# Reading the expert matrices of a mixture-of-experts layer in transfers of 2 MB instead of 1 MB

## The chip, the cores and the metric

The kernel runs on one core of one Trainium2 chip. The metric is the device time of one execution in microseconds, the median of several runs. The engines are PE (TensorE, with its weight loads shown apart as PEld), DVE (VectorE), ACT (ScalarE), POOL (GpSimd) and SP (SyncE, which here only issues transfers). All transfers share the core's 16 DMA engines; those that SP issues stand in queue q1, those of ACT in q10, those of POOL in q0.

## What is computed

One decoder layer over 512 tokens of 1024 features in float32. First the token mixing: adaLN modulation, one input projection, sliding-window attention, a gated linear recurrence, an output projection and a LayerNorm. Then the channel mixing, to which the change belongs:

```python
u = x * (1.0 + scale2) + shift2
logits = t @ router_w + router_b              # 16 experts in 4 groups
# one group per token, then its 2 best experts, their scores made to sum to 1
h = silu(einsum('td,edf->tef', t, w_gate)) * einsum('td,edf->tef', t, w_up)
h = h * combine[..., None]
out = einsum('tef,efd->td', h, w_down)        # D = 1024, FF = 512
x = layer_norm(ALPHA * x + gate2 * out, ln2_g, ln2_b)
```

Each expert has three matrices of 2 MB: gate and up, 1024 x 512, and down, 512 x 1024. All 16 are read once, 100.7 MB in all.

## The kernel before, in words

**Phases.** Up to about 330 us the projections run, with weights that are split in two for exactness; then the output projection and the first LayerNorm, then the router, and from about 437 us the loop over the experts. The end gathers each token's two results, adds them and normalizes.

**Blocks.** The router sorts the (token, expert) pairs by expert and cuts each expert's pairs into blocks of 32 rows. With these inputs there are 40 blocks, of 1 to 5 per expert. The experts are worked in an order that is computed on the chip (`ORDER` in the table `ctrl`, with the first and last block and the number of further blocks of each position); expert 0, 1 and 2 take the first three positions. For a block `b`

- POOL gathers the 32 rows of u into `xring` (line 613), two blocks ahead,
- DVE transposes them to `xs` (line 1278),
- PE does gate and up in `gate_up` (line 1661): 64 matmuls over `k` of 0 to 7, each `k` an eighth of both matrices,
- ACT applies silu (line 877), DVE multiplies (line 1309) and transposes (line 1316) to `hT`,
- PE does `down` (line 1671) for block b after `gate_up` of block b + 1,
- DVE weighs the result into one of four tiles `ysb` (line 1331, `y_weighted`), and signals `y_ev`, for which PE's next `down` waits,
- ACT stores `ysb` to `y_d` in HBM with four transfers of 32 KB, one for each quarter of the columns (line 883, `y_store`), each of 32 rows of 1 KB.

`y_weighted` of block b waits until the stores of block b - 4 have landed (semaphores `y_st`), since it writes the same tile. DVE does in a row, for each block: columns of x for the next block, gate times up, the columns of h, then `y_weighted` of the block before.

**Matrices.** There are three slots, `wgu[slot][0]` (gate), `wgu[slot][1]` (up) and `wdn[slot]` (down), used in turn by the positions. The gate of slot 0 has two places: `wg_first` for position 0 and `wg0_later` from position 3 on, which is free earlier, so that gate is read ahead. SP issues all reads, on one queue. Positions 0, 1 and 2 are read while the output projection and the router run; position 1 goes to memory that the output projection frees piece by piece (semaphore `wo_used`). For each later position, `refill` (lines 542 to 550) waits until PE has done the last `gate_up` of the slot's old expert (`gu_ps`), issues gate and up, waits for its last `down` (`d_ps`) and issues down.

Before the change every matrix is read in two halves. In `piece` (line 498) the half of gate or up is the `k` of 0 to 3 or 4 to 7; with `(p k)` on the rows of the matrix, a partition's share of the matrix is 16 KB in one run of HBM, and the half's 8 KB:

```python
def piece(e, slot, m, half):
    ks = slice(4 * half, 4 * half + 4)
    sp.dma_start(wgu[slot][m][:, ks, :], (wg_v, wu_v)[m][e][:, ks, :]).then_inc(gu_in[slot][half], 16)
```

The semaphore `gu_in[slot][half]` counts gate's and up's landing of one half together. PE waits for half 0 ahead of `k` = 0 and for half 1 ahead of `k` = 4 of an expert's first block:

```python
if landed is not None and k % 4 == 0:
    pe.wait_ge(gu_in[slot][k // 4], landed)
```

`warm()` lets PE run two matmuls on expert 0's gate ahead of the loop.

**The tail.** When all blocks' stores but the last four have landed (those stay in `ysb`), POOL gathers each token's rows of `y_d` (line 646), and PE adds them with matmuls (lines 1707 and 1715). DVE and ACT normalize, SP stores the output.

Of the kernel before, what the change touches and what calls it, by code (L numbers as in the profile page):

```python
# [17 lines left out]
P = 128  # L18
# [53 lines left out]
NSLOTS = 3  # L72

# [40 lines left out]
def hybrid_layer(nc, x, c, ada_w, ada_b, w_in, attn_sink, rel_bias, conv_w, conv_b, lru_wa, lru_ba,  # L114
# [12 lines left out]
    with ctx:  # L127
# [183 lines left out]
        wgu, wdn = [], []  # L311
# [92 lines left out]
        wd_v = moe_w_down[0].rearrange("e (p a c) n -> e p a c n", p=P, c=2)  # L404
# [3 lines left out]
        def load_gate_up(sp, e, slot, half):  # L408
            ks = slice(4 * half, 4 * half + 4)
            for m, v in enumerate((wg_v, wu_v)):  # L410
                sp.dma_start(wgu[slot][m][:, ks, :], v[e][:, ks, :]).then_inc(gu_in[slot][half], 16)

        def load_down(sp, e, slot):
            for half in range(2):
                sp.dma_start(wdn[slot][:, 2 * half:2 * half + 2, :], wd_v[e][:, half, :, :]).then_inc(dn_in[slot], 16)
# [3 lines left out]
        def _(sp):  # L419
# [71 lines left out]
            for half in range(2):  # L491
                ks = slice(4 * half, 4 * half + 4)
                sp.dma_start(wg_first[:, ks, :], wg_v[0][:, ks, :]).then_inc(gu_in[0][half], 16)
                sp.dma_start(wgu[0][1][:, ks, :], wu_v[0][:, ks, :]).then_inc(gu_in[0][half], 16)
# [3 lines left out]
            def piece(e, slot, m, half):  # L498
                ks = slice(4 * half, 4 * half + 4)
                sp.dma_start(wgu[slot][m][:, ks, :], (wg_v, wu_v)[m][e][:, ks, :]).then_inc(gu_in[slot][half], 16)  # L500

            for m in range(2):
                for half in range(2):
                    sp.wait_ge(S["wo_used"], 2 * m + half + 1)
                    piece(1, 1, m, half)
            for half in range(2):
                sp.wait_ge(S["wo_used"], 5 + half)
                sp.dma_start(wdn[1][:, 2 * half:2 * half + 2, :], wd_v[1][:, half, :, :]).then_inc(dn_in[1], 16)
# [6 lines left out]
            for half in range(2):  # L515
                piece(2, 2, 0, half)
# [4 lines left out]
            for half in range(2):  # L521
                piece(2, 2, 1, half)
# [13 lines left out]
            for half in range(2):  # L536
                piece(e, 0, 0, half)
# [4 lines left out]
            def refill(e, slot, last):  # L542

                sp.wait_ge(S["gu_ps"], last + 1)
                for half in range(2):
                    if slot > 0:
                        piece(e, slot, 0, half)
                    piece(e, slot, 1, half)
# [1191 lines left out]
```

## Time and profile before

| | |
|---|---|
| median of 3 runs | 709.27 us (705.72 to 710.53) |
| span of the profiled execution | 699.3 us |
| instructions | 15619 |
| PE / PEld busy | 637.4 us (91%) / 429.8 us (61%) |
| DVE / ACT / POOL busy | 386.4 / 221.7 / 77.5 us |
| DMA | 83070 packets, 188.20 MB, 269 GB/s over the span |

The span goes from the first to the last instruction that the profiler saw. The time of a run also holds the start and the end around it; the profiled execution has no device time of its own beside its span, so the median stands for it, 10.0 us over the span. A busy PE is not PE at its peak, since matmuls are pipelined. A DMA share can come out a little over 1, since it adds the packets' own times. A packet in the queue rows is one piece, or one of the small completions with which each of the 16 engines reports a transfer's end.

### The profile page before, as it was taken

Reading aid. Unit: us, or ns where it says so; the run is one execution under the profiler, and the core shown is the slowest. Engines: PE = TensorE matmul, PEld = TensorE weight load, DVE = VectorE, ACT = ScalarE, POOL = GpSimd, SP = SyncE. Lnnn points to the kernel's source line nnn. Section 1 sums busy time; section 2 is a strip of 40 time slices with the busy share of each in tenths; the row PEclk is TensorE's granted clock in tenths of the full one; section 3 lists DMA queues with packets and bytes.
Section 4 is the critical chain, followed back from the end, with each engine's and each line's share of the span. In section 5 each row is a group of like instructions: output and inputs, shape, how many; then the busy total and the mean of one; then the engine's idle time right before and its main releaser. Section 6 shows DMA issues by size and latency. Waiting matters only on the chain.

```text
span 699.3 us, 15619 instructions
## 1 busy us (share of the span) xinstructions
PE 637.4 (91%) x6021; PEld 429.8 (61%) x6022; DVE 386.4 (55%) x769; ACT 221.7 (32%) x452; POOL 77.5 (11%) x135
## 2 busy tenths in 40 slices
PE   4789999998899999999999974779999999999984
PEld 0367665676677677777778853445555555656563
DVE  0283544365689897548585548654343343333456
ACT  0252543374865655545450052000000000000121
POOL 0050001030000000000000001112221122211310
PEclk9899999999999999999999985999999999999997
DMA  9989866556242233222379797799999999999972
GB/s 328 376 284 304 294 236 240 182 216 199 61 120 61 60 92 91 73 79 60 122 244 424 284 389 284 292 407 419 365 421 418 420 418 420 419 419 419 419 285 121
DMA packets 83070, 188.20 MB, mean 269 GB/s; under 512 B 7084, under 2 KB 59404, under 8 KB 67672
## 3 DMA queue, kind: packets, MB, share of 16 engines
q1 hardware_dynamic: 67808, 148.72, 56.6%
q0 software_dynamic: 7184, 31.74, 12.3%
q10 hardware_dynamic: 8040, 7.23, 3.0%
q8 instruction: 24, 0.39, 0.2%
q14 instruction: 14, 0.11, 0.0%
HBM read 174.12 MB, written 13.54 MB: 268 GB/s over the span
## 4 chain that ended last, share of the span: by engine, by line
PE 69%; DVE 10%; DMA 9%; ACT 5%; issue 4%; SPq 2%; ACTq 0%; DVEq 0%; PEldq 0%
PE psum L1661 18%; PE psum L1671 8%; PE psum L1461 8%; PE psum L1462 7%; PE psum L1463 7%; DMA wd<-in_moe_w_down_dram 4%; DMA ada<-in_ada_w_dram 3%; PE psum L1418 2%; PE psum L1582 2%; PE psum L1584 2%; PE psum L1583 2%; DMA raw<-in_w_in_dram 2%; PE psum L1707 2%; PE psum L1504 2%; PE psum L1532 1%
## 5 line engine op out<-in xcount | busy, mean ns | idle before, releaser
L1661 PE MATMUL psum<-wu,xs 128*32 128x256 f32 x1280 | 148.8, 383 | 3.8 <-issue 3.8
L1461 PE MATMUL psum<-uh,whi 128*128 128x512 f32 x336 | 137.6, 410 | 1.2 <-DVE wlo L952 1.2
L1462 PE MATMUL psum<-ul,whi 128*128 128x512 f32 x336 | 131.2, 391 | 0.0
L1463 PE MATMUL psum<-uh,wlo 128*128 128x512 f32 x336 | 131.1, 390 | 0.0
L1661 PE MATMUL psum<-wg,xs 128*32 128x256 f32 x864 | 99.1, 380 | 6.4 <-issue 4.0
L952 DVE TENSOR_TENSOR wlo<-raw,whi 128x1024 fp32r<-128x1024 f32 x42 | 51.3, 1223 | 68.5 <-ACT whi L685 68.3
L1278 DVE STREAM_TRANSPOSE xs<-xring 128x256 f32<-128x256 f32 x40 | 26.3, 657 | 106.1 <-PE psum L1661 106.1
L877 ACT ACTIVATE hsil<-psum 64x256 f32<-64x256 f32 x40 | 15.1, 377 | 218.1 <-PE psum L1661 218.1
L1661 PEld LDWEIGHTS psum<-wg,xs 128*32 128x32 f32 x864 | 51.5, 110 | 47.8 <-issue 18.8
L1671 PE MATMUL psum<-wd,hT 128*32 128x256 f32 x1280 | 78.5, 381 | 2.3 <-DMA wd<-in_moe_w_down_dram 2.3
L1461 PEld LDWEIGHTS psum<-uh,whi 128*128 128x128 f32 x336 | 63.2, 188 | 21.9 <-issue 7.4
L1661 PEld LDWEIGHTS psum<-wu,xs 128*32 128x32 f32 x1280 | 71.8, 110 | 7.2 <-issue 6.4
L1462 PEld LDWEIGHTS psum<-ul,whi 128*128 128x128 f32 x336 | 63.3, 188 | 13.8 <-issue 1.9
L1463 PEld LDWEIGHTS psum<-uh,wlo 128*128 128x128 f32 x336 | 63.2, 188 | 13.6
L1671 PEld LDWEIGHTS psum<-wd,hT 128*32 128x32 f32 x1280 | 44.7, 110 | 27.9 <-issue 2.9
L685 ACT ACTIVATE whi<-raw 128x1024 fp32r<-128x1024 f32 x42 | 44.2, 1054 | 19.7 <-DMA raw<-in_w_in_dram 19.7
L1661 PE MATMUL psum<-wg_later,xs 128*32 128x256 f32 x416 | 49.1, 389 | 0.2
L613 POOL DMA_INDIRECT xring<-u_d,idn x40 | 38.8, 971 | 30.8 <-POOL idn L628 30.0
L1418 PE MATMUL psum<-ada,cact 128*32 128x512 f32 x192 | 30.3, 731 | 12.5 <-DVE cact L940 7.9
L802 ACT ACTIVATE ssb<-ssb,negm 128x256 f32<-128x256 f32 (+1 forms) x64 | 30.1, 474 | 22.3 <-DVE sm L1049 22.2
L1661 PEld LDWEIGHTS psum<-wg_later,xs 128*32 128x32 f32 x416 | 24.4, 112 | 19.9 <-issue 6.4
L617 POOL COPY idn<-idx 128x1 uint32<-128x1 uint32 x2 | 0.6, 276 | 281.5 <-DVE idx L1256 281.5
(286 smaller groups left out, 827.2 us busy)
## 6 DMA issues: line engine op xcount, KB each, us to landing
wu<-in_moe_w_up_dram SPq DMA_DIRECT2D x32, 1024.0 KB, 15.6
wd<-in_moe_w_down_dram SPq DMA_DIRECT2D x32, 1024.0 KB
wg<-in_moe_w_gate_dram SPq DMA_DIRECT2D x22, 1024.0 KB, 13.3
raw<-in_w_in_dram SPq DMA_DIRECT2D x42, 512.0 KB, 4.1
ada<-in_ada_w_dram POOLq DMA_DIRECT2D x16, 1024.0 KB, 6.6
wg_later<-in_moe_w_gate_dram SPq DMA_DIRECT2D x10, 1024.0 KB, 12.4
ada<-in_ada_w_dram SPq DMA_DIRECT2D x8, 1024.0 KB, 14.6
y_d<-ysb ACTq DMA_DIRECT2D x144, 32.0 KB
```

Source lines behind the costliest of these rows:

```text
L613: pool.indirect_dma_start(xring[par][:, :], None, u2_g, bass.IndirectOffsetOnAxis(ap=idn[par][:, 0:1], axis=0)).then_inc(gath[par], 16)
L685: A(whi[t % 3][:, :, :], raw[t % 3][:, :].rearrange("p (k n) -> p k n", k=KT), ACT.Copy)\
L802: A(v, v, ACT.Exp, bias=negm[:, n % 4, 2 * a + b:2 * a + b + 1], accum_out=rsum[:, n % 4, 2 * a + b:2 * a + b + 1]).then_inc(S["exp_done"], 1)
L877: A(hsil[64:128, :], psum[0:64, 0, 0:256], ACT.Silu).then_inc(S["silu_done"], 1)
L952: V.tensor_tensor(wlo[t % 3][:, :, :], r3, whi[t % 3][:, :, :].bitcast(F32), ALU.subtract)\
L1278: V.transpose(xs[:, :, :].rearrange("p k i -> p (k i)"), xring[n][:, :].rearrange("i (p k) -> i k p", k=KT)).then_inc(S["xs_rdy"], 1)
L1418: ins = mmul(out_[r:r + 32, :], cact[:, j:j + 1].to_broadcast([P, 32]), weights[:, g * 512:(g + 1) * 512], start=(j == 0), stop=(j == 7))
L1461: mmul(bank[s % 2], h[:, k, :], uh[:, k, :], start=(k == 0), stop=False)
L1462: mmul(bank[s % 2], h[:, k, :], ul[:, k, :], start=False, stop=False)
L1463: ins = mmul(bank[s % 2], l[:, k, :], uh[:, k, :], start=False, stop=(k == KT - 1))
L1661: ins = mmul(psum[32 * g:32 * g + 32, 0, 0:256].rearrange("p (a m) -> p a m", a=2), xs[:, k, :], w[:, g % 2], start=(k == 0), stop=(k == K ...
L1671: ins = mmul(psum[32 * g:32 * g + 32, 3, 0:256], hT[:, k, :], wdn[slot][:, k, g * 256:(g + 1) * 256], start=(k == 0), stop=(k == FT - 1))
```

## The change

Every expert matrix but those of expert 1 is read in one transfer of 2 MB. A partition's 16 KB are one run in HBM and in SBUF, so each of the 128 pieces is 16 KB. `load_down`, and `matrix` in place of `piece`, issue one transfer. The two semaphores of a slot now stand for the two matrices, `gu_in[slot][m]`, no longer for the two halves, and PE waits for both ahead of `k` = 0. Expert 1 keeps its half transfers, as the memory for it comes free in halves; each of its matrices counts 32 on its semaphore where others count 16, and `EXTRA` holds what slots 1, 2 and 0 add. Which transfers wait for which of PE's steps is as before.

```diff
--- before.py
+++ after.py
@@ -70,6 +70,9 @@
 TCOL = NBLK + 5
 ZERO_ROW = (NBLK + 3) * SUB
 NSLOTS = 3
+
+
+EXTRA = (32, 32, 16)
 
 
 C_ID, C_LOW, C_HOT, C_TOK, C_EXP, C_LT, C_GT, C_COLG, C_SEL, C_END = 0, 128, 256, 640, 644, 660, 676, 692, 693, 709
@@ -401,18 +404,12 @@
         ada_v = ada_w[0].rearrange("(p j) n -> p j n", j=8)
         wg_v = moe_w_gate[0].rearrange("e (p k) f -> e p k f", p=P)
         wu_v = moe_w_up[0].rearrange("e (p k) f -> e p k f", p=P)
-        wd_v = moe_w_down[0].rearrange("e (p a c) n -> e p a c n", p=P, c=2)
+        wd_v = moe_w_down[0].rearrange("e (p c) n -> e p c n", p=P)
         u2_g = u2_d.rearrange("t (j n) -> (t j) n", j=4)
         y_v = y_d.rearrange("r (g n) -> g r n", g=4)
 
-        def load_gate_up(sp, e, slot, half):
-            ks = slice(4 * half, 4 * half + 4)
-            for m, v in enumerate((wg_v, wu_v)):
-                sp.dma_start(wgu[slot][m][:, ks, :], v[e][:, ks, :]).then_inc(gu_in[slot][half], 16)
-
         def load_down(sp, e, slot):
-            for half in range(2):
-                sp.dma_start(wdn[slot][:, 2 * half:2 * half + 2, :], wd_v[e][:, half, :, :]).then_inc(dn_in[slot], 16)
+            sp.dma_start(wdn[slot][:, :, :], wd_v[e]).then_inc(dn_in[slot], 16)
 
 
         @block.sync
@@ -488,38 +485,35 @@
             for t in range(NT):
                 sp.dma_start(x1[:, t, :], x[0, t * P:(t + 1) * P, :]).then_inc(x1_in, 16)
             sp.wait_ge(S["y_lo"], KT)
-            for half in range(2):
-                ks = slice(4 * half, 4 * half + 4)
-                sp.dma_start(wg_first[:, ks, :], wg_v[0][:, ks, :]).then_inc(gu_in[0][half], 16)
-                sp.dma_start(wgu[0][1][:, ks, :], wu_v[0][:, ks, :]).then_inc(gu_in[0][half], 16)
+            sp.dma_start(wg_first[:, :, :], wg_v[0]).then_inc(gu_in[0][0], 16)
+            sp.dma_start(wgu[0][1][:, :, :], wu_v[0]).then_inc(gu_in[0][1], 16)
             load_down(sp, 0, 0)
 
 
-            def piece(e, slot, m, half):
-                ks = slice(4 * half, 4 * half + 4)
-                sp.dma_start(wgu[slot][m][:, ks, :], (wg_v, wu_v)[m][e][:, ks, :]).then_inc(gu_in[slot][half], 16)
+            def matrix(e, slot, m):
+                sp.dma_start(wgu[slot][m][:, :, :], (wg_v, wu_v)[m][e]).then_inc(gu_in[slot][m], 16)
 
             for m in range(2):
                 for half in range(2):
+                    ks = slice(4 * half, 4 * half + 4)
                     sp.wait_ge(S["wo_used"], 2 * m + half + 1)
-                    piece(1, 1, m, half)
+                    sp.dma_start(wgu[1][m][:, ks, :], (wg_v, wu_v)[m][1][:, ks, :]).then_inc(gu_in[1][m], 16)
             for half in range(2):
+                cs = slice(2 * half, 2 * half + 2)
                 sp.wait_ge(S["wo_used"], 5 + half)
-                sp.dma_start(wdn[1][:, 2 * half:2 * half + 2, :], wd_v[1][:, half, :, :]).then_inc(dn_in[1], 16)
+                sp.dma_start(wdn[1][:, cs, :], wd_v[1][:, cs, :]).then_inc(dn_in[1], 16)
             sp.wait_ge(S["wo_used"], KT)
             sp.dma_start(iota[:, :], consts[:, C_IOTA:C_IOTA + 64 + P]).then_inc(iota_in, 16)
             for g in range(4):
                 sp.dma_start(gate2c[32 * g:32 * g + 32, :],
                              mod_flat[2 * D + 256 * g:2 * D + 256 * g + 256].partition_broadcast(32)).then_inc(ln1_in, 16)
             sp.dma_start(iota_tok[:, :], consts[:, C_SEQ:C_SEQ + P]).then_inc(ln1_in, 16)
-            for half in range(2):
-                piece(2, 2, 0, half)
+            matrix(2, 2, 0)
             sp.wait_ge(S["part_ps"], 3)
             sp.wait_ge(S["fin_n"], NT)
             for t in range(2):
                 sp.wait_ge(u2_st[t], 16)
-            for half in range(2):
-                piece(2, 2, 1, half)
+            matrix(2, 2, 1)
             sp.wait_ge(S["u2_done"], NT)
             sp.wait_ge(u2_st[2], 16)
             load_down(sp, 2, 2)
@@ -533,8 +527,7 @@
             e = expert_at(slice(ORDER + 3, ORDER + 4))
             sp.wait_ge(S["wcol_ps"], 1)
             sp.wait_ge(S["route_done"], 1)
-            for half in range(2):
-                piece(e, 0, 0, half)
+            matrix(e, 0, 0)
 
             def last_block(i):
                 return sp.value_load(ctrl[0:1, i], min_val=0, max_val=NBLK - 1)
@@ -542,10 +535,9 @@
             def refill(e, slot, last):
 
                 sp.wait_ge(S["gu_ps"], last + 1)
-                for half in range(2):
-                    if slot > 0:
-                        piece(e, slot, 0, half)
-                    piece(e, slot, 1, half)
+                if slot > 0:
+                    matrix(e, slot, 0)
+                matrix(e, slot, 1)
                 sp.wait_ge(S["d_ps"], last + 1)
                 load_down(sp, e, slot)
 
@@ -556,8 +548,7 @@
                 e = expert_at(bass.ds(3 * trip + (ORDER + 3), 1))
                 last = last_block(bass.ds(3 * trip + LAST, 1))
                 sp.wait_ge(S["gu_ps"], last + 1)
-                for half in range(2):
-                    piece(e, 0, 0, half)
+                matrix(e, 0, 0)
             e = expert_at(slice(ORDER + NE - 1, ORDER + NE))
             refill(e, 0, last_block(slice(LAST + 12, LAST + 13)))
             sp.dma_start(g2r[:, :], ln2_g[0].partition_broadcast(P)).then_inc(rows_in, 16)
@@ -1640,7 +1631,7 @@
 
             def warm():
 
-                pe.wait_ge(gu_in[0][0], 32)
+                pe.wait_ge(gu_in[0][0], 16)
                 for k in range(2):
                     mmul(bank[4], ident, wg_first[:, k, :], start=True, stop=True)
 
@@ -1654,8 +1645,9 @@
                     pe.sem_inc(S["pe_went"], 1)
                 pe.wait_ge(S["xs_rdy"], b + 1)
                 for k in range(KT):
-                    if landed is not None and k % 4 == 0:
-                        pe.wait_ge(gu_in[slot][k // 4], landed)
+                    if landed is not None and k == 0:
+                        for m in range(2):
+                            pe.wait_ge(gu_in[slot][m], landed)
                     for g in range(4):
                         w = (gate, wgu[slot][1])[g // 2][:, k, :].rearrange("p (a b m) -> p b a m", a=2, b=2)
                         ins = mmul(psum[32 * g:32 * g + 32, 0, 0:256].rearrange("p (a m) -> p a m", a=2), xs[:, k, :], w[:, g % 2],
@@ -1679,20 +1671,20 @@
                         gate_up(b, slot, first=of_first)
                         down(b - 1, slot, landed)
 
-            gate_up(0, 0, 32, first=True, again=False)
+            gate_up(0, 0, 16, first=True, again=False)
             pe.wait_ge(S["ctrl_done"], 1)
             more = pe.value_load(ctrl[0:1, MORE:MORE + 1], min_val=0, max_val=NOVER)
-            more_blocks(0, more, 0, 32, of_first=True)
+            more_blocks(0, more, 0, 16, of_first=True)
             with pe.Fori(0, 5) as trip:
                 for n, (slot, prev) in enumerate(((1, 0), (2, 1), (0, 2))):
                     first = pe.value_load(ctrl[0:1, bass.ds(3 * trip + (FIRST + n + 1), 1)], min_val=1, max_val=NBLK - 1)
-                    landed = trip * 32 + (64 if slot == 0 else 32)
+                    landed = trip * 16 + EXTRA[slot]
                     gate_up(first, slot, landed)
                     more = pe.value_load(ctrl[0:1, bass.ds(3 * trip + (MORE + n + 1), 1)], min_val=0, max_val=NOVER)
-                    down(first - 1, prev, trip * 32 + 32)
+                    down(first - 1, prev, trip * 16 + (16 if prev == 0 else EXTRA[prev]))
                     more_blocks(first, more, slot, landed)
             nblk = pe.value_load(ctrl[0:1, NUM:NUM + 1], min_val=NE, max_val=NBLK)
-            down(nblk - 1, 0, 32 * 6)
+            down(nblk - 1, 0, 16 * 6)
             pe.wait_ge(S["d_ps"], nblk)
             for done in ("gu_ps", "d_ps"):
                 pe.sem_inc(S[done], 3)
```

SP's program in the loop, slot 1 of a trip, before (`wg1`, `wu1`, `wd1` are the slot's gate, up and down; the shape is partitions x float32 elements):

```order
118 L544 REGISTER_ALU
119 L500 ISA [waits gu_ps]
120 L500 DMA wg1_195<-in_moe_w_gate_dram 128x2048
121 L500 DMA wu1_196<-in_moe_w_up_dram 128x2048
122 L500 ISA
123 L500 DMA wg1_195<-in_moe_w_gate_dram 128x2048
124 L500 DMA wu1_196<-in_moe_w_up_dram 128x2048
125 L415 DMA wd1_197<-in_moe_w_down_dram 128x2048 [waits d_ps]
126 L415 DMA wd1_197<-in_moe_w_down_dram 128x2048
```

The same place after:

```order
109 L537 REGISTER_ALU
110 L494 ISA [waits gu_ps]
111 L494 DMA wg1_195<-in_moe_w_gate_dram 128x4096
112 L494 DMA wu1_196<-in_moe_w_up_dram 128x4096
113 L412 DMA wd1_197<-in_moe_w_down_dram 128x4096 [waits d_ps]
```

Six transfers of 2048 elements per partition have become three of 4096, behind the same two waits.

PE's program at the start of `gate_up` for an expert of slot 1, before (each pair of rows is one `k`'s matmuls of gate or up):

```order
1488 L1658 ISA [waits xs_rdy]
1489 L1661 MATMUL psum<-wg1_195,xs_204 32x256 [waits gu_in1_0]
1490 L1661 MATMUL psum<-wg1_195,xs_204 32x256
1491 L1661 MATMUL psum<-wu1_196,xs_204 32x256 x2
...
1497 L1661 MATMUL psum<-wu1_196,xs_204 32x256 x2
1498 L1661 MATMUL psum<-wg1_195,xs_204 32x256 [waits gu_in1_1]
```

The same place after:

```order
1487 L1650 ISA [waits xs_rdy]
1488 L1653 MATMUL psum<-wg1_195,xs_204 32x256 [waits gu_in1_1,gu_in1_0]
1489 L1653 MATMUL psum<-wg1_195,xs_204 32x256
1490 L1653 MATMUL psum<-wu1_196,xs_204 32x256 x2
1491 L1653 MATMUL psum<-wg1_195,xs_204 32x256 x2
```

The wait that stood ahead of the fifth `k` has moved ahead of the first, and the two together now ask for whole matrices.

## Rows read from the trace of the kernel before

**Rows 1.** The page, parts 1 and 2: busy time; the span in 40 slices.

```profile
PE   4789999998899999999999974779999999999984
...
DMA  9989866556242233222379797799999999999972
```

**Rows 2.** Busy time, granted clock and DMA in stretches of the expert loop.

```profile
core 0: us, PE busy (x) PEld busy (x) DVE busy (x) ACT busy (x) POOL busy (x), PEclk, DMA share, GB/s
...
508.00:540.00 32.00, 31.56 (x568) 18.28 (x563) 12.85 (x30) 2.26 (x6) 6.64 (x12) 1.00 1.02 419
...
610.00:637.00 27.00, 26.54 (x479) 15.66 (x480) 10.68 (x25) 1.89 (x5) 5.75 (x10) 1.00 1.02 419
...
667.00:690.00 23.00, 22.13 (x208) 16.68 (x200) 12.29 (x17) 5.21 (x12) 0.94 (x1) 0.93 0.54 214
```

**Rows 3.** The chain that ended last: start, duration, what; two blocks.

```profile
517.38 3.66 PE psum L1661 x64
521.04 1.73 PE psum L1671 x32
522.79 3.66 PE psum L1661 x64
```

**Rows 4.** The chain that ended last, from 620 us on.

```profile
635.83 30.82 DMA wd<-in_moe_w_down_dram
...
666.79 2.58 PE psum L1671 x32
...
669.66 2.80 PE psum L1707 x8
...
674.40 1.93 PE psum L1707 x8
```

**Rows 5.** Who waited for whom, 470 to 700 us.

```profile
PE psum L1671 <- DMA wd<-in_moe_w_down_dram: 2.3, 1, 2.3
```

**Rows 6.** DMA queues, 540 to 575 us: packets, MB, share of 16 engines.

```profile
q1 hardware_dynamic: 1798, 13.03, 88.6%
q10 hardware_dynamic: 1277, 0.87, 7.7%
q0 software_dynamic: 288, 0.79, 5.7%
```

**Rows 7.** DMA queues, 508 to 660 us.

```profile
q1 hardware_dynamic: 7774, 56.61, 88.7%
q10 hardware_dynamic: 5281, 3.61, 7.4%
```

**Rows 8.** DMA queues, 543.6 to 548 us: one block's stores.

```profile
q1 hardware_dynamic: 218, 1.64, 88.5%
q10 hardware_dynamic: 192, 0.13, 9.2%
```

**Rows 9.** DMA queues, 492.6 to 495 us: the expert queue nearly empty.

```profile
q1 hardware_dynamic: 39, 0.24, 43.4%
q10 hardware_dynamic: 204, 0.14, 18.6%
```

**Rows 10.** Timeline of ACT from 539 us: issue of the stores.

```profile
540.25 1.86 ACTq L883 DMA_DIRECT2D y_d<-ysb  x4
```

**Rows 11.** Timeline of DVE from 538 us, line 1331: ysb written, four blocks apart.

```profile
539.56 0.48 DVE L1331 SCALAR_TENSOR_TENSOR ysb<-psum,wcol,gate2c 128x256 f32<-128x256 f32 x1
...
561.43 0.48 DVE L1331 SCALAR_TENSOR_TENSOR ysb<-psum,wcol,gate2c 128x256 f32<-128x256 f32 x1
```

**Rows 12.** One up transfer, issued at 615.3 us: duration of issue, landing.

```profile
L500 SPq DMA_DIRECT2D wu<-in_moe_w_up_dram x1: 381/381/381, 615.3 to 615.3; - x1
DMA to landing us min/median/max: 28.7/28.7/28.7
```

**Rows 13.** Timeline of PE, 640 to 643 us: expert 14 begins.

```profile
642.86 0.41 PE L1661 MATMUL psum<-wg,xs 128*32 128x256 f32 x2
```

**Rows 14.** The page, part 3: DMA queues of the whole span.

```profile
q8 instruction: 24, 0.39, 0.2%
```


## The prediction, made before the changed kernel was run

> **What bounds the kernel now.** I read the page's 40 slices first, then stretches of the expert loop, the chain that ended last, the waits and at last the DMA queues by stretch. In the slices [rows 1] the reader is to see two regimes: up to about slice 19 (332 us) the DMA engines are mostly idle and the change touches nothing, and from slice 27 on PE and DMA both stand at 9. The stretches say it exactly [rows 2]: from 508 to 637 us PE is busy 31.56 of 32 us and 26.54 of 27, and the DMA share is 1.02 at 419 GB/s in each. So two resources are full at once. PE's pace is 5.41 us a block: 3.66 us of gate and up, 1.73 of down, next block at 522.79 after 517.38 [rows 3]. The chain [rows 4] leaves PE for the stream of expert matrices only at the very end: the last down matrix is issued at 635.83, lands 30.82 us later, and the last block's down matmuls start at 666.79. The wait that this costs PE is 2.3 us, once [rows 5]. After it the first matmuls are slow, 2.80 us for eight of L1707 where the next eight take 1.93 [rows 4]; the granted clock of 667 to 690 us is 0.93 [rows 2], so a short part of it ran at 1.2 in place of 2.4 GHz, right after PE had idled. The loop is thus bound by PE, with the stream 2.3 us behind it at the end: a faster stream can win little, anything that holds PE costs in full.
>
> **The change, part by part.** *Cost of a piece.* In 540 to 575 us [rows 6] queue q1 (SP's, the matrices) has 1798 packets of 13.03 MB in 88.6% of 16 engines x 35 us, which is 496.2 us or 276 ns a packet; q10 (ACT's, the results' stores) 43.1 us over 1277, 34 ns; q0 (POOL's gathers) 31.9 us over 288, 111 ns. Mean sizes are 7247, 681 and 2743 bytes. A straight line through q1 and q0 has 36.7 ns per 1000 bytes and 10 ns fixed; it gives 35 for q10, which fits. 13.03 MB are 1590 pieces of 8 KB, so the other 208 packets are the small completions, one per engine and transfer. A piece of 8 KB is then about 310 ns, one of 16 KB about 610.
>
> *What it takes away.* Per expert (6.29 MB) 384 pieces and 48 completions fewer, 432 x 10 ns / 16 engines = 0.27 us. The last ten experts (positions 6 to 15 of the order) are streamed without a pause, from where q1 is nearly empty at 492.6 to 495 us [rows 9] to the landing at 666.65: 2.7 us. Half of SP's issues go too; SP is on the chain only where it waits for PE or for a full queue, so I count them at nothing.
>
> *What it adds: whole matrices.* PE now waits for both whole matrices ahead of a new expert's first matmul, where it waited for halves. The tight place is expert 14: its last half of up was issued at 615.3 and took 28.7 us, landing at 644.0 [rows 12], while PE began the expert at 642.86 [rows 13] with the first halves. With the stream 2.1 us earlier there (0.27 x 8) the whole lands at 641.9, ahead of PE. Expert 15's last up lies the 2.1 MB of down ahead of 666.65, which at q1's 13.03 MB in 35 us [rows 6] are 5.6 us: at 661.0, less 2.4 (0.27 x 9) at 658.6. PE starts it at about 659.1 (642.86 + 3 x 5.41), as expert 14 has three blocks. So nothing is lost if the pieces keep the rate; if they do not gain, about 1.2 us, at a place where the stream sets the end anyway. Below nothing it can't be: no wait is removed.
>
> *What it adds: longer turns.* This is the term I build on. While q1 is full, the stores of q10 advance in step with it. A block stores 4 transfers of 32 rows, per engine 8 rows and 4 completions, 192 packets in all. From 543.6 to 548 us exactly 192 are served, beside 218 of q1 [rows 8]: per engine 12 turns against 13.6. With q1 nearly empty (39 packets) 204 take 2.4 us [rows 9]. And a turn of 276 + 34 ns x 12, plus three turns of a gather at 111, is 4.05 us, which fits 4.4. So each small packet waits for one packet of q1, completions included. With 16 KB pieces q1's mean packet is (8 x 610 + 10)/9 = 543 ns, and a block's stores take 12 x (543 + 34) + 333 = 7.26 us. PE makes a block in 5.41. In place of keeping up with room to spare, the stores fall behind by 1.85 us a block.
>
> The room is the ring of four `ysb` tiles: DVE writes one at 539.56 and the same again at 561.43 [rows 11], and waits ahead of that write until its stores have landed. ACT issues them at 540.25 [rows 10] and they are through at 548, so 13.4 us are spare. The longer store takes 3.2 us of it, and the 3.3 us from issue (540.25) to first packet (543.6), if the most of it is a line of q1's packets ahead, can up to double; I take 1.9 as an estimate between nothing and 3.3. What is left, 8.3 us, is used after 4 to 5 blocks of an uninterrupted stream. Then DVE stands at line 1331; queued behind it are the next block's columns of x (line 1278) and the product of gate and up, and PE's down matmuls wait for `y_ev`, so PE goes at the stores' pace.
>
> *The sum.* From 508 to 660 us q10 serves 5281 packets and q1 7774 of 56.61 MB [rows 7]. In 16 KB pieces these are 3455 and 432 completions, 3887 turns in all. With at most four blocks (768 packets) outstanding, PE can be (3887 + 768)/192 = 24.2 blocks on when that stream ends, where it was 5281/192 = 27.5 on. That is 3.3 blocks x 5.41 = 17.9 us, less the stream's own 2.7: 15.2 us. From it go the wait of 2.3, of which some 0.7 stay as the last products need DVE (-1.6), and half of what the slow clock cost after it, ((2.58 - 1.73) + (2.80 - 1.93))/2 = 0.9. Sum +12.7 us: span 699.3 to 712.0. The runs' median of 709.3 lies 10.0 over the profiled span (start and end around it), so 722.0. Bounds of this term: where the stream runs dry between experts the stores drain at once (204 in 2.4 us), and the loss could shrink to an estimated 5 us less the 2.5; if less than four blocks' stores can be outstanding (issue and landing take 3 us, half a block), 3 us are added, and if PE's idling brings more stretches at 1.2 GHz, a few more: +20.
>
> *A rule against the rows.* The Trainium skill, "DMA: Bandwidth & Descriptors" (Queues, rings and completion order), has an engine change between queues only after a whole packet, typically of 9 to 17 descriptors. By that, one turn would be a transfer's whole share of an engine, 2.5 us, and four store transfers 10 us a block, so that the kernel before would already be held; [rows 8] show 4.4 us and one turn per piece, and I go by them. The same page's fit of a fixed 2.0 us per transfer (Anatomy of one DMA) speaks for the change, 6 us an expert; a share of 1.02 [rows 2] shows that queued transfers hide it.
>
> **The rivals.** *One: the turn does not grow* (the engine, or the one who writes its descriptors, cuts a 16 KB piece, or the queues take turns by bytes). For it: no packet of q1 here is over 8 KB, so nothing shows how a longer one is treated. Then the stores are as before and only the stream's gain counts: the wait 1.6 us, the clock up to 1.7, so -1.6 to -3.3, say 706.7. If the piece is really split in two when descriptors are written, the change does not do what it says, nothing is gained, and expert 14's whole-matrix wait only moves PE to the stream's end: 709.3. *Two: the piece of 16 KB is itself slow.* The instruction queue has 24 packets of 0.39 MB, 16 KB each, in 0.2% [rows 14]: 0.93 us each, where the line gives 0.61; against it, they come singly, with latency in them. At 0.65 us the stream would be 40 ns x 384/16 = 1 us longer per expert and 10 us over ten, with longer turns beside: 735. It decides from 0.62 on, where a 16 KB piece costs what two of 8 KB do. *Three: a large gain by fewer fixed costs.* PE is busy 31.56 of 32 us, so it can't exceed rival one's.
>
> **How the numbers follow.** Longer turns 0.57, predicted 722.0, its own range 714 to 729. Turn unchanged 0.25 (706.7), piece split 0.12 (709.3), slow piece 0.04, large gain or another gain 0.02. A change of under 1% (7.1 us) can't be told from none. Longer turns fall under that bound if the stream often runs dry, about 0.07 of the 0.57; rival one passes 1% downward rarely, 0.03 of 0.25. Slower 0.54, same 0.41, faster 0.05. The range takes in rival one: 704.5 to 729.
>
> **What would show it.** Right: waits of DVE L1331 for y_d stores, none before; a block pace over 7 us late in the loop; in a stretch of full q1, q10's packets equal in number to q1's, and a row of q1 near 543 ns a packet; PE's wait for wd gone. Wrong: a pace of 5.41 throughout and q10 with 192 packets in about 4.4 us; q1's mean packet at 276 ns would show the split. A stream under 419 GB/s would show rival two.

## The result and the profile after

The changed kernel takes 720.36 us, median of four runs (719.48 to 722.11), against 709.55 us for the kernel before (four runs, 705.72 to 710.53). By these two medians it is slower by 10.8 us, a ratio of 1.0152. The ratio on record is 1.0189, with a 95% interval of 1.0155 to 1.0222; it corresponds to 707.0 us for the kernel before, the level of its further runs below (medians of 706.8 to 707.5 us), and to a loss of 13.4 us. The profiled execution took 721.03 us, its span is 719.1 us.

I read the waits of the expert loop first. Columns: who waited for whom, us in total, times, the longest.

```profile
ACT hsil L868 <- issue: 47.7, 7, 7.2
...
DVE ysb L1322 <- DMA y_d<-ysb: 20.7, 7, 3.4
...
PE psum L1653 <- DVE h_sb L1300: 10.6, 8, 1.9
...
DVE hT L1307 <- remote: 8.8, 1, 8.8
```

The second row is the new one. There are four `ysb` tiles, used in turn like a ring. Seven times DVE stands before it overwrites one (line 1322, which was 1331) until the stores of that tile have landed. PE then stands for DVE's `h_sb` (third row). No row names a wait for an expert matrix; that of [rows 5] is gone. The last row stands alone, in the last block, and comes up again below.

The stretches after, with the columns of [rows 2]:

```profile
508.00:540.00 32.00, 31.89 (x578) 19.27 (x576) 12.79 (x30) 2.26 (x6) 6.90 (x12) 1.00 1.02 422
...
575.00:610.00 35.00, 34.31 (x624) 21.46 (x617) 12.90 (x30) 2.26 (x6) 6.91 (x12) 1.00 1.01 424
610.00:637.00 27.00, 23.71 (x420) 14.22 (x412) 9.21 (x21) 1.77 (x5) 4.87 (x10) 1.00 1.02 426
637.00:667.00 30.00, 22.26 (x384) 13.07 (x384) 9.01 (x23) 1.61 (x5) 4.33 (x7) 1.00 0.99 411
667.00:690.00 23.00, 18.41 (x224) 9.72 (x224) 7.62 (x27) 2.24 (x4) 7.50 (x8) 0.85 0.51 183
```

Until 610 us nothing has changed: PE is full. From there on it is busy 23.71 of 27 and 22.26 of 30 us, where it was busy 26.54 of 27 before, at a granted clock of 1.00 and with the stream at 426 GB/s where it was 419. So the stream is not slower; PE is held by something else. DVE's timeline says where that begins (in brackets: idle before, and for whom):

```profile
607.04 0.48 DVE L1322 SCALAR_TENSOR_TENSOR ysb<-psum,wcol,gate2c 128x256 f32<-128x256 f32 x1
612.45 0.48 DVE L1322 SCALAR_TENSOR_TENSOR ysb<-psum,wcol,gate2c 128x256 f32<-128x256 f32 x1
620.07 0.48 DVE L1322 SCALAR_TENSOR_TENSOR ysb<-psum,wcol,gate2c 128x256 f32<-128x256 f32 x1 [2.24 <-DMA y_d<-ysb]
626.85 0.48 DVE L1322 SCALAR_TENSOR_TENSOR ysb<-psum,wcol,gate2c 128x256 f32<-128x256 f32 x1 [2.80 <-DMA y_d<-ysb]
634.19 0.48 DVE L1322 SCALAR_TENSOR_TENSOR ysb<-psum,wcol,gate2c 128x256 f32<-128x256 f32 x1 [3.00 <-DMA y_d<-ysb]
```

The step from write to write is 5.4 us, then 7.6, 6.8 and 7.3. Measured at ACT's `hsil` (line 868), from 615.62 to 665.93 us, seven blocks take 50.3 us. The same seven take 38.3 us (615.72 to 653.97) in a further run of the kernel before, the first experiment. That is 12.0 us.

The chain that ended last has left PE for the stores:

```profile
604.74 1.76 PE psum L1663 x32
607.04 0.49 DVE ysb L1322
609.16 24.89 DMA y_d<-ysb
634.19 0.49 DVE ysb L1322
636.30 26.74 DMA y_d<-ysb
663.18 0.50 DVE ysb L1322
```

A store issued at 609.16 us lands 24.9 us later, four blocks on, and its landing releases the write of the tile; the next link does the same. In [rows 10] and [rows 8] a block's four stores were through 7.8 us after their issue. The queues show why, in a stretch of full stream, 575 to 610 us (packets, MB, share of 16 engines):

```profile
q1 hardware_dynamic: 928, 13.42, 89.9%
q0 software_dynamic: 288, 0.79, 5.6%
q10 hardware_dynamic: 929, 0.64, 5.6%
```

There are as many packets of q10 (small stores and completions) as of q1 (matrices), 929 to 928, and a packet of q1 takes 89.9% x 560 us / 928 = 543 ns. In [rows 6] q1 had 1798 packets of 276 ns and q10 with 1277 had served all there was. I call one packet of q1 and one of q10 a turn. The 16 engines have 560 us of time in these 35 us, so a turn is now 560/928 = 0.603 us, and the 12 turns of a block's stores take 7.24 us against PE's 5.41.

### The profile page after: what moved, and what is told of

Its sections match the earlier page's. It is cut to its first block, busy times and chain, and to the rows that moved or that the text cites. A ratio compares the mean times of both kernels' runs of the same rounds, so it can differ in the third digit from the quotient of the medians.

```text
span 719.1 us, 15527 instructions
## 1 busy us (share of the span) xinstructions
PE 640.8 (89%) x6021; PEld 435.3 (61%) x6022; DVE 385.5 (54%) x769; ACT 221.4 (31%) x452; POOL 77.6 (11%) x135
## 4 chain that ended last, share of the span: by engine, by line
PE 63%; DMA 12%; DVE 10%; ACT 6%; issue 6%; SPq 1%; ACTq 1%; DVEq 0%; PEldq 0%
PE psum L1653 17%; PE psum L1663 7%; DMA y_d<-ysb 7%; PE psum L1452 7%; PE psum L1454 7%; PE psum L1453 7%; DMA x_sb<-in_x_dram 3%; PE psum L1409 2%; PE psum L1573 2%; PE psum L1575 2%; PE psum L1574 2%; DMA raw<-in_w_in_dram 2%; PE psum L1699 2%; ACT whi L676 1%; PE psum L1533 1%
## 5 line engine op out<-in xcount | busy, mean ns | idle before, releaser
L1653 PE MATMUL psum<-wu,xs 128*32 128x256 f32 x1280 | 153.1, 390 | 5.7 <-issue 5.5
L1653 PEld LDWEIGHTS psum<-wg,xs 128*32 128x32 f32 x864 | 53.4, 110 | 55.3 <-issue 27.9
L1663 PEld LDWEIGHTS psum<-wd,hT 128*32 128x32 f32 x1280 | 46.6, 110 | 26.7 <-issue 3.5
L1653 PE MATMUL psum<-wg_later,xs 128*32 128x256 f32 x416 | 53.6, 407 | 3.2 <-DVE h_sb L1300 1.6
L1653 PEld LDWEIGHTS psum<-wg_later,xs 128*32 128x32 f32 x416 | 26.7, 116 | 23.2 <-issue 11.7
L1409 PE MATMUL psum<-ada,cact 128*32 128x512 f32 x192 | 28.2, 687 | 13.6 <-DVE cact L931 8.0
L1300 DVE TENSOR_TENSOR h_sb<-psum,hsil 64x128 f32<-64x128 f32 x80 | 23.5, 294 | 15.6 <-ACT hsil L868 10.2
```

The lines of the kernel that those rows point to most:

```text
L1300: V.tensor_tensor(h_sb[64 * a:64 * a + 64, :], psum[64:128, 0, P * a:P * a + P], hsil[64:128, P * a:P * a + P], ALU.mult).then_inc(S["h_do ...
L1409: ins = mmul(out_[r:r + 32, :], cact[:, j:j + 1].to_broadcast([P, 32]), weights[:, g * 512:(g + 1) * 512], start=(j == 0), stop=(j == 7))
L1653: ins = mmul(psum[32 * g:32 * g + 32, 0, 0:256].rearrange("p (a m) -> p a m", a=2), xs[:, k, :], w[:, g % 2], start=(k == 0), stop=(k == K ...
L1663: ins = mmul(psum[32 * g:32 * g + 32, 3, 0:256], hT[:, k, :], wdn[slot][:, k, g * 256:(g + 1) * 256], start=(k == 0), stop=(k == FT - 1))
```

## The experiments

All times are medians. The ratios, with their 95% intervals, are those on record against runs of the kernel before made beside each run (medians 706.8 us for the first four runs, 707.5 for the next four, 706.8 for the last four); they differ by some tenths of a per cent from the quotients of the medians. Beside my theory (a block's turns on q10 take longer than PE's block) stood three rivals: that the fewer and larger transfers, or the waits for whole matrices, cost the time; that the loss arises in the gathers at the end of the loop; and that the stores matter in some other way than by their turns.

**The kernel before, once more.** No edit.

> The kernel before, unchanged, as a run of its own, to see how far its profile and its time vary. Both theories: within 0.5% of the other runs of it. The profile shown first had a span of 699.3 us, which may be a short one: if a usual span lies about 2 us under a usual time, as with the changed kernel (719.1 of 721.0), it should come out near 707 us, and the 7 us between must then stand in some stretch that I can name.

Measured: 706.95 us (10 runs), 1.0008 [0.9982, 1.0033], span 707.8 in the profiled execution of 709.73 us. So only 1.9 us lie outside a span, not 10.0. The span is 8.5 us longer than that of the profile shown before, and the chain says where: in the last block's gate and up.

```profile
655.65 3.66 PE psum L1661 x64
659.31 1.73 PE psum L1671 x32
661.08 2.84 PE psum L1661 x40
663.92 0.82 issue
664.74 0.66 PE psum L1661 x4
...
669.05 1.34 PE psum L1661 x4
670.38 0.83 issue
671.21 1.78 PE psum L1661 x6
673.00 2.64 PE psum L1671 x32
```

The matmuls that took 3.66 us now last from 661.08 to 673.00, in small groups with idle time that no recorded wait explains. In that time POOL issues the gathers of the final rows, one every 1.25 us:

```profile
660.43 0.95 POOL L646 DMA_INDIRECT fin<-y_d,yrow  x1 [8.94 <-issue]
...
669.22 0.94 POOL L646 DMA_INDIRECT fin<-y_d,yrow  x1 [0.31 <-issue]
```

The kernel after has the same stall (its last `hsil` comes 13.8 us after the one before, and DVE's single wait of 8.8 us above is part of it), so it is no part of the difference. The execution whose rows stand ahead of the prediction was one without it. Like for like the spans of these two executions are 707.8 and 719.1: 11.3 us. By the medians, 706.95 and 720.36 us, it is 13.4; the profiled execution of the kernel before was 2.8 us above its median.

**2 MB transfers with 8 KB pieces.** From the kernel after; the halves of a row land in changed places, which keeps the pieces apart, and the matmuls read them there.

```diff
-            sp.dma_start(wdn[slot][:, :, :], wd_v[e]).then_inc(dn_in[slot], 16)
+            sp.dma_start(halves(wdn[slot][:, :, :]), swapped(wd_v[e])).then_inc(dn_in[slot], 16)
...
-                        ins = mmul(psum[32 * g:32 * g + 32, 3, 0:256], hT[:, k, :],
+                        ins = mmul(psum[32 * g:32 * g + 32, 3, 0:256], hT[:, (k + 2) % FT, :],
```

(gate and up the same way).

> One transfer of 2 MB per matrix and whole-matrix waits as in the changed kernel, but in pieces of 8 KB: each partition's two halves are written in swapped places in SBUF, so that the 16 KB are not one run there, and PE takes the k of x and h in the matching order. Turn theory (each store packet waits for one packet of the expert queue, so a longer piece makes a longer wait): the time of the kernel before, 708 to 711 us, no wait of DVE for stores, a block pace of 5.4 us. Rival (the larger transfer, the fewer completions or the wait for whole matrices cost the time): near the changed kernel, 718 to 722 us.

Measured: 708.64 us, 1.0004 [0.9974, 1.0033]; no wait for a store, 5.4 us a block. Transfer size and whole-matrix waits are all of the change except the piece, and no loss shows with them: the loss is the piece's. The trace does show three waits of PE for an up matrix, 1.4 us in all, one of them (0.6 us) near 646 us, at the expert that the prediction called the tight place. At 575 to 610 us q10 has room again:

```profile
q1 hardware_dynamic: 1687, 13.03, 88.6%
q10 hardware_dynamic: 1259, 0.86, 7.6%
```

**Whole-matrix waits alone**, in the kernel before.

```diff
-                    if landed is not None and k % 4 == 0:
-                        pe.wait_ge(gu_in[slot][k // 4], landed)
+                    if landed is not None and k == 0:
+                        for half in range(2):
+                            pe.wait_ge(gu_in[slot][half], landed)
```

> The kernel before with one edit: PE waits for both halves of gate and up ahead of an expert's first matmul. Turn theory: no more than 1.2 us, mostly none, 709 to 711 us. Rival (the wait for whole matrices costs the time): 5 us or more slower, with new PE waits for gate and up at the start of late experts.

Measured: 709.04 us, 1.0026 [1.0005, 1.0047]. The interval lies just over 1, so 0.4 to 3.3 us could be lost here; but the kernel with 8 KB pieces has the same waits and 1.0004. The trace has one new wait of PE for an up matrix, 0.5 us, at the last expert. I call the cost small, not proven nil.

**16 KB pieces, a block's stores as one transfer**: 8 rows and one completion per engine, 9 turns in place of 12.

```diff
-                for g in range(4):
-                    act.dma_start(y_v[g, bass.ds(b * SUB, SUB), :], ysb[q][32 * g:32 * g + 32, :]).then_inc(y_st[q], 16)
+                act.dma_start(y_w[bass.ds(b * P, P), :], ysb[q][:, :]).then_inc(y_st[q], 64)
```

The rows of a block are laid out in another order in `y_d`, which the gathers at the end do not follow. ACT also spends less on the issue, 0.36 us a block in place of 1.76.

> The changed kernel, but each block's result goes out in one transfer of 128 rows of 1 KB in place of four of 32, so that each engine has 8 rows and 1 completion, 9 turns in place of 12. The rows go to other places in the buffer than the gather at the end reads them from, so the output differs. Turn theory: 9 x 0.543 + 8 x 0.046 + 0.33 = 5.6 us of stores a block against 5.4 of PE's pace: the loss almost gone, 707 to 712 us, DVE's wait for stores under 3 us in all. Rival (the bytes of the big pieces, a slow stream or the whole-matrix wait cost the time): unchanged by it, 717 to 722 us.

Measured: 709.88 us (705.33 to 713.14), 1.0019 [0.9989, 1.0048]. The matrices come in 16 KB pieces as in the kernel after, the same bytes are stored, and three turns fewer a block remove the wait and the loss. In 575 to 610 us:

```profile
q1 hardware_dynamic: 917, 13.26, 88.8%
q10 hardware_dynamic: 914, 0.84, 6.9%
```

Still one to one, but nine turns of 0.611 us are 5.5 us a block, nearly PE's pace.

**Down alone in 16 KB, gate and up alone in 16 KB.** The loads and the counts of their waits are those of the kernel before for the other matrices; the first edit below leaves down as it was (gate and up in 16 KB), the second gate and up.

```diff
-            sp.dma_start(wdn[slot][:, :, :], wd_v[e]).then_inc(dn_in[slot], 16)
+            for half in range(2):
+                cs = slice(2 * half, 2 * half + 2)
+                sp.dma_start(wdn[slot][:, cs, :], wd_v[e][:, cs, :]).then_inc(dn_in[slot], 16)
```

```diff
-            matrix(e, 0, 0)
+            for half in range(2):
+                piece(e, 0, 0, half)
```

> The kernel before with the down matrices alone in transfers of 2 MB and pieces of 16 KB (expert 1's not), a third of the change. Turn theory: the expert queue still has more turns than the stores need (2 of 3 matrices at 8 KB), so nothing is lost: 708 to 711 us, no wait of DVE for stores. Rival (the cost goes with the bytes read in 16 KB pieces): a third of the loss, 712 to 714 us.

> The changed kernel with the down matrices in halves of 8 KB pieces again, two thirds of the change. Turn theory: from 508 to 660 us the expert queue has about 7774/3 + 3887 x 2/3 = 5180 turns for 5281 store packets less up to 768 that may be outstanding, so little or nothing is lost: 708 to 712 us, waits of DVE for stores under 3 us. Rival (cost by the bytes): two thirds of the loss, 715 to 718 us.

Measured: down alone 708.36 us, 1.0017 [0.9990, 1.0043]; gate and up alone 708.55 us, 1.0006 [0.9976, 1.0036]. Neither shows a wait for a store. So the loss does not grow with the number of long pieces; it needs turns that outlast PE's block by enough. With gate and up in 16 KB the queues (575 to 610 us) are at the edge, 12 turns of 560/1226 = 0.457 us, 5.48 us a block:

```profile
q1 hardware_dynamic: 1226, 13.17, 88.6%
q10 hardware_dynamic: 1224, 0.84, 7.4%
```

**No stores of results in the loop**, in the kernel before and the one after. It leaves out the blocks' results in `y_d`; four more zeroing transfers ahead of the loop let the gathers read written memory.

```diff
-                for g in range(4):
-                    act.dma_start(y_v[g, bass.ds(b * SUB, SUB), :], ysb[q][32 * g:32 * g + 32, :]).then_inc(y_st[q], 16)
+                act.sem_inc(y_st[q], 64)
```

> The kernel before without the stores of the blocks' results (ACT raises the stores' semaphores at once, and the whole buffer is zeroed early on so that the gather at the end reads zeros), to be compared with the same edit of the changed kernel. Turn theory: little faster than the kernel before, 705 to 709 us, the stream ahead by 3 to 5 us at the end and PE's wait for the last down matrix gone. Rival: the same.

> The changed kernel without the stores of the blocks' results, edited in the same way. Turn theory: within 1 us of the kernel before edited so, all of the loss gone, a block pace of 5.4 us to the end. Rival (slow pieces, whole-matrix waits, later gathers or later instruction loads): still 8 us or more slower than the kernel before edited so.

Measured: 712.46 and 712.80 us, ratios 1.0062 [1.0022, 1.0101] and 1.0067 [1.0033, 1.0102]. The first lies above the 705 to 709 us expected; that the second lies within 1 us of it was met, at 0.3. The loop starts later, probably by the added zeroing: the first `hsil` comes at 451.0 and 448.6 us, where it was at 440.8 in the further run of before and at 440.2 after. From the first `hsil` to the end of the span they take 264.2 and 263.8 us; with stores it was 267.0 before and 278.9 after. The comparison that matters holds: without stores, 8 and 16 KB pieces take the same time.

**8 KB matrix pieces, stores in 512-byte pieces.** From the kernel before: 16 pieces and 4 completions a block and engine, 20 turns. The two halves of each stored row change places, so that they stay apart.

```diff
-                    act.dma_start(y_v[g, bass.ds(b * SUB, SUB), :], ysb[q][32 * g:32 * g + 32, :]).then_inc(y_st[q], 16)
+                    act.dma_start(y_v[g, bass.ds(b * SUB, SUB), :].rearrange("r (h n) -> r h n", h=2),
+                                  ysb[q][32 * g:32 * g + 32, :].rearrange("p (h n) -> p h n", h=2)[:, ::-1, :]).then_inc(y_st[q], 16)
```

> The kernel before, whose matrices stay in pieces of 8 KB, with the stores of the blocks' results in pieces of 512 bytes in place of 1 KB (the two halves of each row go to swapped places, so the output differs). Turn theory, if every piece is a turn: 4 transfers x (4 pieces + 1 completion) = 20 turns of 276 ns, with their own 0.5 us and the gathers' 0.3 about 6.3 us of stores a block against PE's 5.4: DVE waits for stores late in the loop, block pace about 6.3 there, 5 to 10 us slower than the kernel before, that is 712 to 718 us. The turn theory, if short pieces share a turn: unchanged, 706 to 710 us. Rival (16 KB pieces themselves are what costs): unchanged.

Measured: 712.64 us, 1.0119 [1.0049, 1.0188]. The time is in the range expected, but not by the way expected: there is no wait of DVE for a store. ACT's four issues take longer, and they stand ahead of its next `hsil`:

```profile
609.50 2.97 ACTq L883 DMA_DIRECT2D y_d<-ysb  x4
```

Before it was 1.76 us. The blocks go at 5.3 to 6.2 us, 5.65 in the mean from 505 to 652 us. The stores need more than that, since they are one to one with q1 again at 20 turns of 0.311 us (575 to 610 us below), 6.2 us; but half a microsecond of lag a block does not use up the ring before the stream ends. The number of turns is confirmed, the hold by it is not. The profile is of the fastest of only four runs, 707.57 us, so whether DVE waited in the slower ones, and what the 1.0119 is made of, stays open.

```profile
q1 hardware_dynamic: 1802, 13.17, 89.0%
q10 hardware_dynamic: 1802, 0.74, 7.5%
```

**Gathers held to the end of the last gate and up**, before and after. This holds back the gathers, to see whether the stall, and the loss, hang on them.

```diff
-            pool.wait_ge(S["gu_ps"], third_last + 1)
+            pool.wait_ge(S["gu_ps"], last + 1)
```

> The kernel before, with POOL's last gathers held until PE has done the last block's gate and up, three blocks later than before. In the control's profile PE takes 13.7 us for the last block where it takes 5.4 for others, while POOL issues eight gathers. Theory (the gathers in flight, or POOL's work for them, hold PE): the last block at 5.4 us again, then PE waits some 3 to 5 us for the first gathered rows, in all 3 to 5 us faster, 702 to 705 us. Rival (it is the end of the loop that holds PE, whatever POOL does): the stall stays and the wait for the gathers comes on top, 5 us or more slower.

> The same edit of the changed kernel. Turn theory: the loss by the stores has nothing to do with the gathers at the end, so it stays at 10 to 12 us over the kernel before with the same edit, with seven or so blocks at about 7.2 us. Rival (part of the loss comes from the end): the distance falls to 5 us or less.

Measured: 708.15 us, 1.0038 [1.0009, 1.0067], for the kernel before; 721.22 us, 1.0223 [1.0156, 1.0290], for the one after. The loss stays, 13.1 us between the two; the seven long blocks and the wait are the same:

```profile
DVE ysb L1322 <- DMA y_d<-ysb: 20.9, 7, 3.4
```

The stall in the last block goes (it steps 5.4 us), but nothing is won: neither the 702 to 705 us of the one expectation nor the 5 us more of the other came. PE now stands 7.1 us ahead of the products with the gathered rows. The row below calls it "issue", but the view of line 646 has PE waiting these 7.1 us for the gathers, where the expectation had 3 to 5. In the kernel before:

```profile
PEld psum L1707 <- issue: 8.1, 4, 7.1
```

**Two gathers early, six held**, from the kernel before.

```diff
+                if t == 1:
+                    pool.wait_ge(S["gu_ps"], last + 1)
+                    pool.sem_inc(S["pool_went"], 1)
```

> The kernel before, with the first two of the eight gathers at the end issued where they were and the other six held until the last block's gate and up are done. Theory (gathers hold PE): a stall of about 2 us in the last blocks in place of 8, no wait for the first rows, 700 to 704 us, the fastest of all. Rival (the end of the loop holds PE): the stall of 8 us stays, 707 to 711 us.

Measured: 705.23 us (704.11 to 707.59), 0.9985 [0.9957, 1.0013]. This is the lowest median of all, but not to be told from the kernel before, and it lies between the two expectations (700 to 704 and 707 to 711), so it decides nothing. The experiments lead to no version that clearly beats the kernel before.

Put side by side, the turns of a block at q10 against PE's 5.41 us, each with 560 us over q1's packets in 575 to 610 us as the length of a turn:

| kernel | turns x us | us a block | DVE waits for a store | ratio |
|---|---|---|---|---|
| 8 KB pieces, 2 MB | 12 x 0.332 | 4.0 | none | 1.0004 |
| down in 16 KB | 12 x 0.379 | 4.6 | none | 1.0017 |
| gate and up in 16 KB | 12 x 0.457 | 5.5 | none | 1.0006 |
| all in 16 KB, one store | 9 x 0.611 | 5.5 | none | 1.0019 |
| 8 KB, stores in 512 B | 20 x 0.311 | 6.2 | none in the one profile | 1.0119 |
| after | 12 x 0.603 | 7.2 | 7, 20.7 us | 1.0189 |

In the first two rows q10 has fewer packets than q1, so a block's stores took no longer than this; in the others the counts are equal. No run changed the number of `ysb` tiles, so the part of the ring is read from the traces and not tested by itself.

## Why the prediction came out as it did

The forecast was 722.0 us, 714 to 729 for longer turns (704.5 to 729 with rival one taken in); measured 720.36. The mechanism was the predicted one, but the sum held one term that was too large and two that only the one execution shown before had.

*Cost of a piece.* Estimated 610 ns for 16 KB and 543 ns for q1's mean packet; the mean at 575 to 610 us is 543. Rival two (a slow piece) is out.

*One turn of q1 for each small packet.* Shown: 928 to 929, and by the run with 9 turns against 12 for the same bytes. Rival one is out too: a 16 KB piece is one packet. The Trainium skill, "DMA: Bandwidth & Descriptors" (Queues, rings and completion order), lets an engine change between rings only after a whole packet of some 9 to 17 descriptors. Equal counts of single pieces in three kernels (after, gate and up in 16 KB, stores in 512 bytes) do not agree with it, as [rows 8] did not; the fourth, with one store a block, cannot tell, since there each transfer of either queue has nine packets on an engine. The fixed 2.0 us per transfer that the prediction took from the same page of the Trainium skill, "DMA: Bandwidth & Descriptors" (Anatomy of one DMA), is its fit for transfers that POOL issues; here half as many transfers of SP, in the same pieces, took 1.0004 of the time.

*The block's stores, 7.26 us.* 12 x 0.603 = 7.24 us; the held blocks took 6.8 to 7.6.

*The size of the hold, 15.2 us.* Mis-sized: 12.0. The step that failed is the count "(3887 + 768)/192 = 24.2 blocks" of progress by the stream's end. It took the stream as full from 508 us on, with the stores always behind. But q1 pauses twice more between experts: no 16 KB piece starts from 529.6 to 530.3 and from 563.3 to 563.8 us. The second pause lies in 561 to 566 us:

```profile
q1 hardware_dynamic: 110, 1.54, 79.8%
q10 hardware_dynamic: 453, 0.30, 18.9%
```

In these 5 us 453 packets of q10 are served beside 110 of q1: the lag is worked off and starts anew. From 508 to 660 us q10 came to 4572 packets, not 3887. The count's other number was off the other way: DVE writes 26 results in that time (28 before), 26 x 192 = 4992 packets, so 420 more were outstanding at its end than at its start, not 768. The prediction named the pauses in its lower bound; they should have been in the value.

*"Used after 4 to 5 blocks ... Then DVE stands."* The room was sized nearly right, but a ring was left out. The stores issued at 563.7 us, in the pause, are through 12.3 us later, and each block's take about 1.8 us longer than the last one's; those issued at 591.0 land after 21.3 us, just in time, and those issued at 596.8 come too late, at 619.9. What stands for them is the next write of the same tile, four blocks on. So nine writes after the pause go unhindered (568.70 to 612.45 us), and the tenth, at 620.07, is the first to wait. The sum did not use this step.

*The stream's gain, 2.7 us.* The last down matrix lands at 663.8 us in place of 666.65 (667.8 in the further run): 2.8 and more. It goes nowhere, since PE, held by the stores, starts on it later still.

*Whole-matrix waits at nothing.* Held within the measurement, with the reserve named above (1.0026 for the waits alone, and 0.5 to 1.4 us of waits in two traces). The kernel after shows none, as PE is late there.

*The wait of 2.3 us and the slow clock behind it (-1.6 and -0.9).* Wrong. I read them in a single execution. The further run of the kernel before has no wait for a matrix; there the last block is stretched by about 8 us, and its down matrix is there in time. The kernel after shows no wait for a matrix either, so the change had nothing to take away.

*"The median lies 10.0 over the profiled span (start and end around it)."* Wrong as an explanation: around it are 1.9 us, and this one execution was some 8 us shorter than the median's; the stall that it lacked is 8.3 us in the further run. It did no harm only because the median was the base and the kernel after can have the stall as well.

Together: the hold 3.2 us too high and the two terms 2.5 too low nearly cancel. The spans of the two executions compared above differ by 11.3 us: 12.0 from the seven blocks, and a loop that began 0.6 us earlier. The nearness of 722.0 to 720.36 owes something to luck: two errors of opposite sign, and inside the hold the pauses against the packets outstanding.

What stays open: what holds PE in the last block while POOL issues gathers. The stall leaves that block when the gathers are held back, and without stores, where they start in the third block from the end, it lies in the last but one. But the execution shown before the prediction has the same eight gathers, from 658.46 us on, and its last block is not stretched. The profile calls the stall "issue" and has no packet of the instruction queue in that time. It is argued, not shown, that the gathers have a part in it.

## What to carry to other kernels

Before pieces of a saturating stream are made longer, count the packets (completions too) that other queues must pass on the same engines, multiply by one packet of the stream, and compare with the time in which the next batch of them comes (here 12 x 0.603 us against 5.41); fewer transfers on the small queue (1.0019) paid as much as shorter pieces on the large one (1.0004). A lag of this kind is silent until the ring of buffers is used up, and then for one more round of the ring, so ask how long the stream runs without a gap, and where it is worked off. And a second execution of the unchanged kernel is the first experiment to make: two terms of this sum rested on what one execution showed.

## What was not expected of the hardware

While POOL issues its eight gathers of the final rows, about 1 us each, PE mostly loses 8 to 10 us: 8.3 us in the last block of the further run of before (11.92 where 3.66 are usual), 10.0 us (ahead of PE's weight loads of line 1663) in the kernel with one store. The execution shown ahead of the prediction lost nothing in this way. The 7.1 us with the gathers held to the end are another thing, the wait for the rows. The cuts of a store cost ACT as well as the queue: four issues of 32 rows took 1.76 us in whole rows and 2.97 us in halves of rows.
